# Sample attention: the order of the value products, the place of the value buffers, and when transposes and loads are issued

**Profile.** The page is one execution under the profiler, slowest core; times in us unless marked ns, Lnnn a source line. Parts: engine busy times, 40 slices in busy tenths (PEclk is TensorE's granted clock), DMA queues, the critical chain, the costliest instruction groups (busy, mean ns, idle before and its releaser), DMA issues.

```text
span 1708.6 us, 24883 instructions
## 1 busy us (share of the span) xinstructions
PE 1515.8 (89%) x10007; PEld 1363.8 (80%) x10014; DVE 888.8 (52%) x1579; ACT 554.3 (32%) x977; POOL 436.4 (26%) x460
## 2 busy tenths in 40 slices
PE   6979999999999998989999998999993499999910
PEld 5966679899997666779989897999992489889800
DVE  4026809999997775322546455443273033333327
ACT  4224532211112654410465565101011142222235
POOL 1735425612331000013334332322101200000055
PEclk8999999999998999999999999999997699999965
DMA  5111011222324702643111111254005687878445
GB/s 185 36 30 38 16 44 34 87 95 79 105 79 137 214 26 89 232 133 106 41 44 41 41 37 47 83 184 127 29 4 221 220 294 258 287 261 283 145 155 195
DMA packets 137799, 203.40 MB, mean 119 GB/s; under 512 B 14868, under 2 KB 89108, under 8 KB 137696
## 3 DMA queue, kind: packets, MB, share of 16 engines
q1 hardware_dynamic: 132512, 183.09, 33.2%
q0 software_dynamic: 5184, 18.88, 3.1%
HBM read 148.61 MB, written 53.33 MB: 118 GB/s over the span
## 4 chain that ended last, share of the span: by engine, by line
PE 82%; POOL 6%; DVE 4%; DMA 3%; ACT 2%; issue 2%; POOLq 0%; SPq 0%; DVEq 0%; ACTq 0%
PE psum L525 18%; PE psum L526 18%; PE psum L527 18%; PE psum L1272 10%; PE psum L1103 2%; PE psum L1093 2%; PE psum L1125 2%; PE psum L976 2%; PE psum L1074 2%; PE psum L1264 1%; PE psum L1189 1%; POOL gathered_expert_out L911 1%; POOL y L916 1%; POOL x_by_expert L899 1%; PE psum L1224 1%
## 5 line engine op out<-in xcount | busy, mean ns | idle before, releaser
L525 PE MATMUL psum<-x_hi,ring_hi 128*128 128x384 f32 x768 | 259.1, 337 | 0.5 <-ACT v L1458 0.5
L526 PE MATMUL psum<-x_hi,ring_lo 128*128 128x384 f32 x768 | 256.6, 334 | 0.0
L527 PE MATMUL psum<-x_lo,ring_hi 128*128 128x384 f32 x768 | 256.6, 334 | 0.0
L869 POOL CAST ring_hi<-ring_raw 128x512 fp32r<-128x512 f32 x88 | 66.3, 753 | 613.6 <-PE psum L527 385.4
L525 PE MATMUL psum<-w_hi,x_hi 128*128 128x256 f32 x576 | 173.1, 300 | 6.3 <-DVE channel_vectors L1720 3.7
L1272 PE MATMUL psum<-expert_rows_T,w_gate_up 128*128 128x192 f32 x1024 | 172.1, 330 | 0.7 <-ACT expert_rows_T L1640 0.7
L1272 PEld LDWEIGHTS psum<-expert_rows_T,w_gate_up 128*128 128x128 f32 x1024 | 170.0, 193 | 2.7 <-issue 0.9
L526 PE MATMUL psum<-w_hi,x_lo 128*128 128x256 f32 x576 | 164.6, 286 | 0.0
L527 PE MATMUL psum<-w_lo,x_hi 128*128 128x256 f32 x576 | 164.2, 285 | 0.0
L525 PEld LDWEIGHTS psum<-x_hi,ring_hi 128*128 128x128 f32 x768 | 144.2, 188 | 1.7 <-ACT v L1458 0.7
L526 PEld LDWEIGHTS psum<-x_hi,ring_lo 128*128 128x128 f32 x768 | 144.2, 188 | 1.1
(11 more groups left out here) (325 smaller groups left out, 3152.8 us busy)
## 6 DMA issues: line engine op xcount, KB each, us to landing
w_gate_up<-in_w_gate_up SPq DMA_DIRECT2D x16, 2048.0 KB, 9.9
ring_raw<-in_w_in SPq DMA_DIRECT2D x64, 256.0 KB, 3.4
w_down<-in_w_down SPq DMA_DIRECT2D x16, 1024.0 KB, 5.0
x_by_expert<-zeros SPq DMA_DIRECT2D x32, 384.0 KB, 5.1
expert_rows<-x_by_expert SPq DMA_DIRECT2D x16, 768.0 KB, 5.2
y_by_expert<-expert_out SPq DMA_DIRECT2D x16, 768.0 KB, 4.9
gate_sigmoid<-sigmoid_out SPq DMA_DIRECT2D x15, 576.0 KB, 3.2
w_raw<-in_w_in SPq DMA_DIRECT2D x16, 512.0 KB, 4.3
```

What stands on the lines that cost most here:

```text
L525: nc.tensor.matmul(out, ah, bh, start=first, stop=False)
L526: nc.tensor.matmul(out, al, bh, start=False, stop=False)
L527: return nc.tensor.matmul(out, ah, bl, start=False, stop=last)
L869: link(g.tensor_copy(RHI[:, p_ % 2, :, :], RRAW[:, p_ % 2, :, :]))
```

**Starting point.**

| what | value |
|---|---|
| median of 3 runs | 1710.55 us (1709.26 to 1711.12) |
| profiled execution, its time | 1710.41 us |
| its span in the profile | 1708.6 us |
| mean granted TensorE clock | 0.947 of full speed |
| PE busy | 1515.8 us (89%) |
| VectorE / ScalarE / GpSimd busy | 888.8 / 554.3 / 436.4 us |
| DMA, mean over the span | 119 GB/s |
| share of TensorE in the chain that ended last | 82% |

**Computes.**

```python
def sparse_attention(q, qi, wi, qpos, k, v, ki, n_sel):
    ...
    logits = jnp.einsum('bqhd,bqnhd->bqhn', q, k_sel).astype(jnp.float32) * (HEAD_DIM ** -0.5)
    logits = jnp.where(valid[:, :, None, :], logits, -jnp.inf)
    p = jax.nn.softmax(logits, axis=-1).astype(v.dtype)
    return jnp.einsum('bqhn,bqnhd->bqhd', p, v_sel)

def token_mixers(...):
    z = x @ w_in
    ...
        k_all = jnp.concatenate([past_k.astype(k.dtype), k], axis=1)
        v_all = jnp.concatenate([past_v.astype(v.dtype), v], axis=1)
    ...
    merged = jax.nn.sigmoid(ga) * (attn @ w_branch_attn) + jax.nn.sigmoid(gb) * (rnn @ w_branch_rnn)
    return merged @ w_out, k, v, ki, new_conv, h_last
```

**Patch.** The value products of one sequence go key block by key block, with the four column tiles inside (before: one column tile after the other, with the key blocks inside). The value buffers move to memory where the prompt's keys lay, so both first value loads can be issued once the prompt logits are done. In a step the keys are turned first, into three banks (4, 5, 7) and not two, and ScalarE and VectorE swap which of them they copy; the turned output goes to the second quarter of bank 6. The order of loads on the queue is new. The first two ring pieces of the "ba" blocks are loaded between the loads of sample keys and split as soon as the prompt attention is done. The last sequence's output is turned inside the first "ba" block, after its first third.

```diff
--- before.py
+++ after.py
@@ -177,14 +177,15 @@
     ON = sb("attn_out_T", [128, 4, 128], R6 + 18432 + 20480)
 
     KC = sb("k_cache", [128, 2, 4, 512], R5)
-    VC = sb("v_cache", [128, 2, 4, 512], R6 + 18432)
+    VC = sb("v_cache", [128, 4, TOK], R2 + 18432)
     KTD = sb("k_cache_T", [128, 2, 4, 512], R3)
-    PD = sb("p_sample", [128, 2, LK], R6 + 18432 + 16384)
-    PTD = sb("p_sample_T", [128, 5, 128], R6 + 18432 + 16384 + 5120)
-    OD = sb("attn_out_sample", [128, 2, 128], R6 + 18432 + 16384 + 7680)
-    assert R6 + 18432 + 16384 + 8704 <= END
+    KBANK = (4, 5, 7, 4)
+    PD = sb("p_sample", [128, 2, LK], R6 + 18432)
+    PTD = sb("p_sample_T", [128, 5, 128], R6 + 18432 + 5120)
+    OD = sb("attn_out_sample", [128, 2, 128], R6 + 18432 + 7680)
 
     RING = R6 + 32768
+    assert R6 + 18432 + 8704 <= RING
     assert RING + 12288 <= END
     RRAW = sb("ring_raw", [128, 2, 4, 128], RING)
     RHI = sb("ring_hi", [128, 2, 4, 128], RING + 4096, f32r)
@@ -686,20 +687,30 @@
 
             sp.wait_ge(s_max_done, H * (TP - 2))
             load_keys(0)
+            def load_values(b_):
+                wait(sp, s_smp_values_added, b_ - 1)
+                sp.dma_start(VC[:, :, 512 * (b_ % 2):512 * (b_ % 2) + 512], I["cache_v"][b_].rearrange("(j p) c -> p j c", p=128)
+                             ).then_inc(s_values_loaded[b_ % 2], 16)
+
             sp.wait_ge(s_max_done, H * TP)
             load_keys(1)
+            load_values(0)
+            load_values(1)
             sp.wait_ge(s_values_added, H * TP // 2)
-            for b_ in range(BATCH_S):
-                if 2 <= b_ + 1 < BATCH_S:
-                    load_keys(b_ + 1)
-                wait(sp, s_smp_values_added, b_ - 1)
-                sp.dma_start(VC[:, b_ % 2, :, :], I["cache_v"][b_].rearrange("(j p) c -> p j c", p=128)
-                             ).then_inc(s_values_loaded[b_ % 2], 16)
-
+            for b_ in range(2, BATCH_S):
+                load_keys(b_)
+                if b_ == 3:
+                    for p_ in range(BA_0, BA_0 + 2):
+                        load_piece(p_)
+                if b_ >= 4:
+                    load_values(b_ - 2)
+            for b_ in range(BATCH_S - 2, BATCH_S):
+                load_values(b_)
+
+            sp.wait_ge(s_smp_logits, BATCH_S)
             for p_ in range(BA_0, NPIECE):
-                if p_ == BA_0:
-                    sp.wait_ge(s_smp_values_added, BATCH_S)
-                load_piece(p_)
+                if p_ >= BA_0 + 2:
+                    load_piece(p_)
                 if p_ - BA_0 < KB:
                     n = p_ - BA_0
                     wait(sp, s_block_merged, n - 1)
@@ -875,7 +886,7 @@
                 split_piece(p_)
                 if p_ == 3:
                     g.memset(ZERO[:, :], 0.0).then_inc(s_zero, 1)
-            pool.wait_ge(s_smp_out_turned, BATCH_S)
+            pool.wait_ge(s_attn_lo, TP)
             for p_ in range(BA_0, NPIECE):
                 split_piece(p_)
             pool.wait_ge(s_block_products, 3 * len(blocks))
@@ -1048,6 +1059,10 @@
                     pe.wait_ge(s_piece_split, p_ + 1)
                     for c in range(RB):
                         cs = slice(RC * c, RC * c + RC)
+                        if kind == "ba" and n == 0 and c == 1:
+                            turn_sample_out(BATCH_S - 1)
+                        if kind == "ba" and n == 0 and c == 2:
+                            pe.wait_ge(s_attn_lo, TP + BATCH_S)
                         for k in range(4):
                             kk = 4 * pc + k
                             if kind == "br" and n == 0 and c == 0:
@@ -1143,7 +1158,24 @@
 
             pe.wait_ge(s_masks_ready, 1)
             pe.wait_ge(s_smp_q_cleared, 2)
-            for i in range(BATCH_S + 3):
+
+            def turn_sample_out(b_):
+
+                pe.wait_ge(s_smp_out_stored, b_ + 1)
+                pe.wait_ge(s_attn_lo, TP + b_)
+                tr(PS[:, 6, 128:256], OD[:, b_ % 2, :], IDENT).then_inc(s_smp_out_turned, 1)
+
+            for i in range(BATCH_S + 2):
+                if i < BATCH_S:
+                    pe.wait_ge(s_keys_loaded[i % 2], 16 * (i // 2 + 1))
+                    for hp in range(4):
+                        wait(pe, s_keys_T_stored[(1, 1, 0, 0)[hp]], (2 * i, 2 * i - 1, 2 * i, 2 * i + 1)[hp])
+                        for j in range(4):
+                            last = tr(PS[:, KBANK[hp], 128 * j:128 * j + 128], KC[:, i % 2, j, 128 * hp:128 * hp + 128],
+                                      IDENT)
+                        last.then_inc(s_keys_turned, 1)
+                if 0 <= i - 3:
+                    turn_sample_out(i - 3)
                 if 0 <= i - 2 < BATCH_S:
                     b_ = i - 2
                     pe.wait_ge(s_smp_exp, b_ + 1)
@@ -1152,19 +1184,6 @@
                         last = tr(PS[:, 2 + k // 4, 128 * (k % 4):128 * (k % 4) + 128],
                                   PD[:, b_ % 2, 128 * k:128 * k + 128], IDENT)
                     last.then_inc(s_smp_p_turned, 1)
-                if 0 <= i - 3 < BATCH_S:
-                    b_ = i - 3
-                    pe.wait_ge(s_smp_out_stored, b_ + 1)
-                    wait(pe, s_attn_lo, TP + b_)
-                    tr(PS[:, 7, 0:128], OD[:, b_ % 2, :], IDENT).then_inc(s_smp_out_turned, 1)
-                if i < BATCH_S:
-                    pe.wait_ge(s_keys_loaded[i % 2], 16 * (i // 2 + 1))
-                    for hp in range(4):
-                        wait(pe, s_keys_T_stored[hp % 2], 2 * i + hp // 2)
-                        for j in range(4):
-                            last = tr(PS[:, 4 + hp % 2, 128 * j:128 * j + 128], KC[:, i % 2, j, 128 * hp:128 * hp + 128],
-                                      IDENT)
-                        last.then_inc(s_keys_turned, 1)
                 if 0 <= i - 1 < BATCH_S:
                     b_ = i - 1
                     wait(pe, s_smp_exp, b_)
@@ -1179,18 +1198,18 @@
                     last.then_inc(s_smp_logits, 1)
                 if 0 <= i - 2 < BATCH_S:
                     b_ = i - 2
+                    pe.wait_ge(s_attn_lo, TP + b_)
                     pe.wait_ge(s_smp_p_T_stored, b_ + 1)
                     pe.wait_ge(s_values_loaded[b_ % 2], 16 * (b_ // 2 + 1))
                     wait(pe, s_smp_out_stored, b_)
-                    for hp in range(4):
-                        rows = slice(32 * hp, 32 * hp + 32)
-                        for k in range(5):
-                            v = VC[:, b_ % 2, k, 128 * hp:128 * hp + 128] if k < 4 else V[:, TP, 128 * hp:128 * hp + 128]
+                    c0 = 512 * (b_ % 2)
+                    for k in range(5):
+                        for hp in range(4):
+                            rows, cols = slice(32 * hp, 32 * hp + 32), slice(128 * hp, 128 * hp + 128)
+                            v = VC[:, k, c0 + 128 * hp:c0 + 128 * hp + 128] if k < 4 else V[:, TP, cols]
                             last = mm(PS[rows, 6, 0:128], PTD[:, k, rows], v, start=k == 0, stop=k == 4)
                     last.then_inc(s_smp_values_added, 1)
 
-
-            pe.wait_ge(s_attn_lo, TP + BATCH_S)
             for i in range(NEARLY, len(blocks)):
                 feature_block(i)
 
@@ -1496,27 +1515,27 @@
                     a_(AH[:, :, 128 * t:128 * t + 128], ON[:, :, :], ACT.Copy).then_inc(s_attn_hi, 1)
 
             for i in range(BATCH_S + 3):
+                if i < BATCH_S:
+                    for hp in (1, 3):
+                        act.wait_ge(s_keys_turned, 4 * i + hp + 1)
+                        if hp == 1:
+                            wait(act, s_smp_logits, i - 1)
+                        a_(KTD[:, i % 2, hp, :], PS[:, KBANK[hp], :], ACT.Copy).then_inc(s_keys_T_stored[1], 1)
+                if 0 <= i - 3 < BATCH_S:
+                    b_ = i - 3
+                    act.wait_ge(s_smp_out_turned, b_ + 1)
+                    for r in range(2):
+                        rs = slice(64 * r, 64 * r + 64)
+                        src = PS[rs, 6, 128:256].rearrange("p (k r q) -> p k r q", k=4, r=2)[:, :, r, :]
+                        c = PROMPT + SEQ_S * b_
+                        last = a_(AH[rs, :, c:c + SEQ_S], src, ACT.Copy)
+                    last.then_inc(s_attn_hi, 1)
                 if 0 <= i - 2 < BATCH_S:
                     b_ = i - 2
                     act.wait_ge(s_smp_p_turned, b_ + 1)
                     wait(act, s_smp_values_added, b_)
                     a_(PTD[:, :, :], PS[:, 2:4, :].rearrange("p a b -> p (a b)")[:, 0:LK].rearrange("p (k n) -> p k n", k=5),
                        ACT.Copy).then_inc(s_smp_p_T_stored, 1)
-                if 0 <= i - 3 < BATCH_S:
-                    b_ = i - 3
-                    act.wait_ge(s_smp_out_turned, b_ + 1)
-                    for r in range(2):
-                        rs = slice(64 * r, 64 * r + 64)
-                        src = PS[rs, 7, 0:128].rearrange("p (k r q) -> p k r q", k=4, r=2)[:, :, r, :]
```

(23 more changed lines are left out.)

**Estimate beforehand.** TensorE and the waits of one sequence after another were taken to bound the sample attention. Savings of 12, 5, 9 and 5 us, together 31 us, less 10 us given back, made 21 us less: 1689.5 us, range 1682 to 1698.

**After the run.** Change in run time: -1.3%.

| | before | changed |
|---|---|---|
| median of 4 runs each | 1710.53 us (1709.26 to 1711.12) | 1688.49 us (1683.52 to 1693.37) |
| ratio | | 0.9872, 95% interval 0.984 to 0.9904 |
| profiled execution, its time | 1710.41 us | 1690.85 us |
| its span, mean granted clock | 1708.6 us, 0.947 | 1689.0 us, 0.943 |
| a step of the sample attention | 8.30 us | 5.75 us |

The kernel became 22.0 us faster; 1689.5 us was forecast. The changed kernel's lines are numbered anew: L1174 is now the transpose of cached keys (L1165 before), L1184 that of the weights (L1152), L1166 that of the output (L1159), L1196 and L1197 are the logits (L1177, L1178), L1210 the products with the values (L1189), L1906 VectorE's copy of turned keys, L1920 the row maximum, L526 to L528 the products of a block.

A forecast was written before the change was run, and what follows sets the result against it.

The forecast's parts named there:

- The value products: Sample attention: five rounds of the column tiles take 1.6 us, not 3.11 us; 1.5 us less in 8 steps, 12 us.
- Keys turned first: Sample attention steps: with a third bank, ScalarE's backlog is hidden, about 1 us in 5 or 6 steps, 5 us.
- The late key load: Sample attention: TensorE stood 9.03 us for a late-issued key load; issued about a step earlier, 9 us less.
- The ring's wait: After the last value product: the ring piece loaded and split only then (4.93 us) is ready, 5 us less.
- The 10 us held back: Sample attention: given back for loads landing late, the second step's wait and the bare end, 10 us together.
- the second step: Sample attention: must wait for keys 2, whose load starts only when keys 0 are turned; part of 10 us.
- the bare end: End of sample attention: no keys left to turn, so the last sequences' maximum, exponential and transpose lie bare; part of 10 us.

**Why the time was forecast right, and one term of the sum wasn't.**

**The main cause.** The sample attention, from VectorE's last scaling of the prompt attention to the first block product (the stretch), took 75.1 us before and 52.6 us after. Of these 22.5 us, 12.8 us come from five steady steps (one step a sequence) that take 5.75 us and not 8.30 us, and 4.5 us from the first steps, which gain by the same means: with either half of them undone, 2.0 or 2.5 us of the 4.5 us were lost again. The remaining 5.1 us come from the end, where the first ring pieces are loaded early: with these loaded late again the stretch was 4.0 us longer. The shorter step has two parts that need each other: the value products going round the column tiles, and the keys turned first with a third bank. Either alone brings the step only to 7.3 to 7.4 us (7.39 us with the new value order in the kernel before, 7.29 us with the old value order in the changed kernel); together 5.75 us. Of the second part no run shows which of its pieces (the keys first, the third bank, the swap of the copying engines) does it.

**The value products, expected at 1.1 to 2.1 us and booked at 1.6 us: right in kind, a little too dear.** Before, 40 passes one column tile after the other took 3.11 us, 78 ns each. Round the tiles they took 1.11 us where nothing delayed them (two lines of the chain of waits of the changed kernel with its sample loads in their old order, where L1206 are the value products; start us, duration us):

```profile
693.82 1.12 PE psum L1206 x40
...
709.29 1.11 PE psum L1206 x40
```

That is 2.0 us less a sequence, 2.8 times faster. The estimate came from a row of the same kernel, the logits' short products (8 passes, 0.42 us with their tail), and its lower bound was the true one: in the changed kernel's timeline the first four rounds start at 702.48 us and the fifth at 703.36 us, 0.22 us a round, and the tail comes once. The Trainium skill, in "TensorE: Matmul & The Clock Gate", section "Measured speedup vs the span model", gives 2.38 times for three column tiles of 32; the trace here agrees in kind, with 2.8 times for four tiles, again less than the number of tiles.

**Keys turned first, expected at 1 us a step: right in size, wrong as a term that simply adds.** With the keys first and the old value order the step was 7.29 us, 1.0 us less than before, and TensorE had no wait left in it. TensorE's wait for ScalarE's copy, which was to pay for this, was 0.8 us at most in the kernel before (us in total, times, longest), so about 0.2 us of the gain is not explained by it:

```profile
PE psum L1165 <- ACT k_cache_T L1519: 3.6, 6, 0.8
```

But this term and the value products' don't add up one by one. Alone in the kernel before, the new value order should have taken 2.0 us off the step and took 0.9 us: TensorE then stands 1.0 us a step for the exponential (9.4 us in all: 2.1 us once, 1.0 us in each of seven others), which had been hidden by the long value products. The transposes of keys, 2.1 us of work, put right behind the value products, hide it again. So in the changed kernel's steady step TensorE has one wait left, 0.38 us for VectorE's copy of keys, which stands behind the softmax on VectorE. What was booked as 1.5 + 1.0 us a step came out as 2.55 us, with the parts 0.9 us and 1.65 us in one order of adding them, and 1.0 us and 1.55 us in the other.

**The late key load, expected to give 9 us: this step failed; before, the late load cost 0.05 us.** The chain of waits of the kernel before has a line of 9.03 us for a load of keys from 717.95 us, and the prediction took it for a time in which TensorE stood. The chain follows back from the landing to the issue of a load, and shows nothing of what TensorE does meanwhile. TensorE went through a whole step in it, and was busy for 7.80 us of the 9.00 us from 718 us. The busy times of the kernel before for that stretch (window, length, busy us and count of PE, PEld, DVE, ACT, POOL, then granted clock, DMA share, GB/s) say it in one row:

```profile
718.00:727.00 9.00, 7.80 (x82) 6.20 (x81) 2.82 (x6) 4.13 (x10) 0.00 (x0) 1.00 0.69 236
```

and so does its list of waits, with all that TensorE waited for loads of keys in the whole stage (us in total, times, longest; L1165 is the transpose of keys):

```profile
PE psum L1165 <- DMA k_cache<-in_cache_k: 0.4, 1, 0.4
```

The step in which the load landed took 8.35 us beside 8.30 us of the others, since its lateness fell into the wait for ScalarE's copy (0.25 us there, where 0.76 us were usual). With the new loads and early ring pieces but the old steps the stretch was 70.86 us, 4.2 us less than before, and 4.0 us of that came off at the end, where the ring was waited for; a gain of 9 us more would have made it about 62 us. What the new order of loads does is different: it isn't a gain of its own, it lets the steps be short. Its undoing in the changed kernel brought waits for key loads of 8.8 us in all and a stretch 6.0 us longer. There a key load is issued one step ahead and took 8.1 us in the median to land, more than a step of 5.75 us.

**The ring's wait, expected at 4.93 us: right.** With the pieces loaded late again 4.92 us passed between the last value product and the first block product, and the stretch was 4.0 us longer. The 4.93 us were the time from the last value product to the first block product; TensorE turned the last output in it and stood for the ring itself (L525 is the first block product, L870 the split) for

```profile
PE psum L525 <- POOL ring_lo L870: 4.2, 1, 4.2
```

In the changed kernel the last output is turned inside the first block.

**The 10 us held back for late loads, the second step and the bare end: too much, and by luck it made up for part of the 9 us that weren't there.** Late loads hardly appeared: the changed kernel's step is 5.75 us to the hundredth five times running, while loads moved 340 to 371 GB/s in the two windows from 690 to 710 us. The step that turns the keys of sequence 2 waited 1.1 us for them. The bare end is real: from the end of the sixth value products to the first block product the change saved 5.1 us, no more than the ring's wait, although two sequences' value products in it should have saved 4 us. Without keys to turn, maximum and exponential are exposed, and in this execution the clock had fallen to half when the last value products ran (2.36 us; 1.33 us at full clock with the ring pieces late). Term by term as measured: 8 times 2.0 us for the value products, about 6 times 1.0 us for the order inside a step, 5 us for the ring and nothing for the key load are 27 us; 22.5 us are left of them, so 4.5 us were given back, not 10 us. The forecast's own terms were 31 us less 10 us: the key load was 9 us too much, the value products 4 us and the order inside a step 1 us too little, and what was given back 5.5 us too much. The time came out about 1 us from the forecast because these errors nearly cancel, which is luck.

**What to carry to other kernels.**

A transfer's piece in a chain of waits is the time from its issue to its landing; what it cost is the idle time of the engine that needed it, in the list of waits, or the difference of the period that holds it from its neighbours. Savings inside a software pipeline don't add: work that is taken away may have hidden a latency, so after each term look for what stood behind it, and put independent work (here the transposes of the next keys) into that gap. And a shorter step asks for loads issued earlier: compare the time to landing with the new step, not with the old one.

**What the runs showed of the hardware.**

**The clock after the start of the prompt attention.** The same code ahead of the change took a different time from execution to execution, and the granted clock goes with it. Busy times by window (columns as in the row of windows above: PE, PEld, DVE, ACT, POOL, then granted clock, DMA share, GB/s), kernel before:

```profile
550.00:555.00 5.00, 5.00 (x22) 2.59 (x22) 2.65 (x12) 2.20 (x9) 0.00 (x0) 0.50 0.98 278
555.00:560.00 5.00, 5.00 (x36) 2.63 (x34) 3.32 (x9) 2.62 (x9) 0.00 (x0) 0.78 1.01 295
560.00:565.00 5.00, 4.59 (x36) 2.40 (x31) 4.00 (x16) 3.08 (x11) 0.00 (x0) 1.00 0.99 287
```

The same view of the changed kernel:

```profile
555.00:560.00 5.00, 5.00 (x21) 2.74 (x20) 3.40 (x10) 1.77 (x7) 0.00 (x0) 0.50 1.00 294
560.00:565.00 5.00, 5.00 (x28) 2.82 (x26) 2.75 (x10) 2.59 (x9) 0.00 (x0) 0.50 1.00 288
565.00:570.00 5.00, 5.00 (x27) 2.15 (x24) 2.37 (x8) 2.22 (x9) 0.00 (x0) 0.68 0.98 287
```

TensorE was busy in all these windows. It ran at 0.50, the lower of its two levels (1.2 GHz), to about 557 us in one execution and to about 568 us in the other. Between the same two copies of prompt output on VectorE 10.33 us passed in the kernel before (554.91 to 565.24) and 13.25 us in the changed one (557.82 to 571.07): 2.9 us of the 4.2 us by which the stretch began later. Another 2.9 us were there before it (554.91 and 557.82), and 1.6 us were won back just ahead of the stretch, where the granted clock was 0.84 before and 1.00 after (670 to 680 us). In the six profiled experiments the stretch began between 674.75 and 680.55 us, and the four executions of the changed kernel go with their mean clock: 1683.52 us at 0.948, 1686.14 us at 0.946, 1690.85 us at 0.943, 1693.37 us at 0.941. The Trainium skill, in "TensorE: Matmul & The Clock Gate", section "What's actually happening", says that the number of matmuls at the lower clock when a kernel starts varies from run to run; the traces agree (0.95 and 0.88 granted in the first 20 us), and they show the same in the middle of the kernel. For effects of a few us the length of the stage itself is therefore the better measure.

**A short stop can cost twice.** Behind the 4.2 us wait for the ring the kernel before ran its first block products at half the clock; the changed kernel, which idled for the last softmax, ran its last value products and only the first of the block products so. Busy times by window of the kernel before, from 749 us:

```profile
749.00:755.00 6.00, 5.63 (x18) 5.66 (x19) 0.56 (x1) 0.00 (x0) 2.10 (x3) 0.50 0.42 147
```

and of the changed kernel, from 729 us:

```profile
729.00:731.00 2.00, 2.00 (x40) 1.71 (x34) 0.00 (x0) 0.00 (x0) 0.00 (x0) 0.50 0.53 168
731.00:733.00 2.00, 2.00 (x12) 1.90 (x9) 0.00 (x0) 0.37 (x1) 0.00 (x0) 0.75 0.06 16
733.00:739.00 6.00, 6.00 (x37) 5.97 (x36) 2.12 (x5) 0.44 (x2) 0.64 (x2) 1.00 0.00 0
```

In the first the granted clock is 0.50 for the whole window, in the second it is full from 733 us. Six us at half the clock are 3 us lost, beside the wait itself. Whether a stop costs this is not settled by its length alone. The changed kernel with late ring pieces had the same waits ahead of its last value products (two for the turn of an output, 2.6 us in all, and 0.84 us right before them), and ran them at full clock:

```profile
728.00:730.00 2.00, 1.24 (x40) 0.97 (x40) 0.00 (x0) 0.37 (x1) 0.00 (x0) 1.00 0.00 0
```

Behind its 5.0 us wait for the ring the clock was 0.50 again, as in the kernel before. With the sample loads in the old order it fell after a wait of 3.0 us for keys.
